# Top-k scores of the second half in bursts over two bank pairs, rope by plane, values dealt between the rows, and q and k loaded with the last score

## The diff under test

- The top-k groups of the second half are made by `bursts` (two scores, then up to four value products) in place of `delayed` (one score, up to two value products). Their scores take banks 4 and 5 and banks 0 and 1 by turns; those of the first half keep 4 and 5.
- The projection around them has banks 2 and 3 instead of 0 to 3. It deals out the value steps between the row items (`odd_rows_values`, till now in the second half only) in place of putting the second column's values at the end, and the load MBL stands at a place between the rows. `odd_rows_values` now deals values in twos.
- Rope by plane, in all four projections: each row item takes one bank for each of its two planes. As soon as a plane is done VectorE multiplies it with cos and sin in one instruction over 128x1024 that reads the plane twice, and its bank is free; before, both planes were multiplied first with cos and then with sin, and both banks came free after the second. The instructions' number and size are the same.
- In the second half's odd projection rows and values have all eight banks, in place of the rows 0 to 5 and the values 6 and 7.
- The load of q and k of the dilated attention is a step of its own (OK), issued with the last score that reads the buffer two head pairs before; v still comes with the last value product (OL). q is loaded ahead of k.

```diff
@@ def odd_rows_values
-            want = 8 + (len(halves) - 8) * items // 16
+            want = 8 + (len(halves) - 8) * items // 16 // 2 * 2
@@ def topk_groups
-    for g in delayed(segs, BEHIND, PAUSE):
+    for g in bursts(segs, 4, 1, NEXA) if h else delayed(segs, BEHIND, PAUSE):
@@ def odd_groups
             out.append(s)
+            if s[0] == "UE" and s[2] == 2 * h + 1 and s[3] == 1 and s[1] + 2 < 8:
+                out.append(("OK", h, s[1] + 2))
             if s[0] == "UV" and s[2] == 2 * h + 1 and s[3] == 1 and s[1] + 2 < 8:
                 out.append(("OL", h, s[1] + 2))
@@ def steps
-    yield ("RING", (0, 1, 2, 3))
-    yield from spread(odd_proj(0, late_norm(5, 0), joined(quarters(("HL", 2, 0), 9, 18, 27, 36), quarters(("HL", 3, 0), 45, 54, 58, 63),
-                                                           {"end": [("MBL", 1)]})), topk_groups(1), 0.05, 0.97)
+    yield ("RING", (2, 3))
+    yield from spread(odd_rows_values(0, late_norm(5, 0), joined(quarters(("HL", 2, 0), 9, 18, 27, 36), quarters(("HL", 3, 0), 45, 54, 58, 63),
+                                                           {40: [("MBL", 1)]})), topk_groups(1), 0.05, 0.97)
     yield ALL
     yield from wout_steps(0, 1, 2)
-    yield ("OL", 0, 0)
-    yield ("OL", 0, 1)
+    for hp in range(2):
+        yield ("OK", 0, hp)
+        yield ("OL", 0, hp)
...
-    yield ("RING", (6, 7), None, (0, 2, 4))
     yield from odd_rows_values(1, late_norm(5, 1), joined(quarters(("HL", 0, 1), 9, 18, 27, 36), quarters(("HL", 1, 1), 45, 54, 58, 63)))
@@ def count
         elif k == "J":
             l, h, m, c, part = s[1:]
-            if part == 0:
-                p = A.next("pair", A.rows)
-                A.take(s, p, p + 1)
-            A.bank[s] = A.bank[s[:5] + (0,)]
+            if part % 2 == 0:
+                A.take(s, A.main())
+            A.bank[s] = A.bank[s[:5] + (part - part % 2,)]
...
-            if part == 3:
-                n = A.up("t2", s)
-                A.up("t1", s)
-                for b in A.bank[s]:
-                    A.give(b, ("t2", n))
+            if part % 2:
+                name = "t2" if part == 3 else "t1"
+                A.give(A.bank[s][0], (name, A.up(name, s)))
...
-            b = 4 if k == "AE" or (s[3] if k == "BE" else n) % 2 == 0 else 0 if k == "BE" else 2
+            b = 4 if (s[3] if k == "BE" else n if k != "AE" or s[1] > 7 else 0) % 2 == 0 else 2 if k in ("RE", "UE") else 0
...
+        elif k == "OK":
+            h, hp = s[1:]
+            A.mark(s, *ROWS_DONE, *ATT_DONE, "mm", "om", "se")
             A.up(f"ol{hp % 2}", s, by=32)
@@ vector engine
-                elif k == "J" and s[5] == 3:
-                    l, h, m, c, _ = s[1:]
-                    n = V("t2", s)
-                    x = pair2(A.bank[s][0])
-                    cos, sin = (rope[c % 2][:, q, :].unsqueeze(1).to_broadcast([128, 2, 512]) for q in range(2))
+                elif k == "J" and s[5] % 2:
+                    l, h, m, c, part = s[1:]
+                    name, tile_of = ("t1", t1) if part == 1 else ("t2", t2)
+                    n = V(name, s)
+                    x = bank(A.bank[s][0]).unsqueeze(1).to_broadcast([128, 2, 512])
...
-                    tt(t1[n % 2][:], x, cos, ALU.mult).then_inc(sems["t1"], 1)
-                    tt(t2[n % 2][:], x, sin, ALU.mult).then_inc(sems["t2"], 1)
+                    tt(tile_of[n % 2][:], x, rope[c % 2][:], ALU.mult).then_inc(sems[name], 1)
@@ sync engine
                     name, x, nt = f"ol{hp % 2}", hp % 2, 1024 * (h + 1)
+                    dma(qO[x][:], qk_d[8 + hp][:, h * 1024:(h + 1) * 1024], name)
                     dma(kO[x][:, 0:nt], qk_d[hp][:, 0:nt], name)
-                    dma(qO[x][:], qk_d[8 + hp][:, h * 1024:(h + 1) * 1024], name)
```

More of the change, by code:

```diff
@@ L190, in first_norm @@
         yield ("SQ", 0, c, k2)
[L193 to L211, removed]
 def odd_rows_values(h, late, spill):
@@ L503, in steps @@
     yield from down_steps(1, 0, 1, 5)
-    yield ("RING", (6, 7), None, (0, 2, 4))
     yield from odd_rows_values(1, late_norm(5, 1), joined(quarters(("HL", 0, 1), 9, 18, 27, 36), quarters(("HL", 1, 1), 45, 54, 58, 63)))
     yield ALL
-    yield ("OL", 1, 0)
-    yield ("OL", 1, 1)
+    for hp in range(2):
+        yield ("OK", 1, hp)
+        yield ("OL", 1, hp)
     yield from wout_steps(1, 0, 6)
@@ L551, in __init__ @@
         self.norm = None
-        self.rows = (0, 2, 4, 6)
         self.turn = {}
@@ L681, in count @@
             A.norm = s[2] if len(s) > 2 else None
-            A.rows = s[3] if len(s) > 3 else [b for b in A.ring if b % 2 == 0]
         elif k == "W":
@@ L976, in count @@
             A.mark(s, *ROWS_DONE, *ATT_DONE, "mm", "om")
+            A.up(f"ov{hp % 2}", s, by=32)
+        elif k == "OK":
+            h, hp = s[1:]
+            A.mark(s, *ROWS_DONE, *ATT_DONE, "mm", "om", "se")
             A.up(f"ol{hp % 2}", s, by=32)
-            A.up(f"ov{hp % 2}", s, by=32)
         elif k == "UF":
@@ L1383, in tensor @@
                     base = N("hn", s)
-                    b = A.bank[s][part // 2]
+                    b = A.bank[s][0]
                     t, = weight_tiles(s)
                     cols = slice((part // 2) * 128, (part // 2) * 128 + 128)
-                    if part == 0:
+                    if part % 2 == 0:
                         banks_free(s)
-                        weights(t)
+                    weights(t)
                     for q in range(4 * (part % 2), 4 * (part % 2) + 4):
@@ L1469, in tensor @@
                     i, j = s[1:]
-                    S = pair2(4)
+                    S = pair2(A.bank[s][0])
                     banks_free(s)
@@ L1491, in tensor @@
                     banks_free(s)
-                    pe.wait_ge(f"ol{hp % 2}", V(f"ol{hp % 2}", ("OL", c // 2, hp)))
+                    pe.wait_ge(f"ol{hp % 2}", V(f"ol{hp % 2}", ("OK", c // 2, hp)))
                     for r in range(4):
@@ L2161, in sync @@
                         dma(MB[h][q][:], mb_d[q][:, h * 1024:(h + 1) * 1024], "mbl")
-                elif k == "OL":
+                elif k == "OK":
                     h, hp = s[1:]
-                    for name in ROWS_DONE + ATT_DONE + ("mm", "om"):
+                    for name in ROWS_DONE + ATT_DONE + ("mm", "om", "se"):
                         sp.wait_ge(name, N(name, s))
@@ L2170, in sync @@
                     name, x, nt = f"ol{hp % 2}", hp % 2, 1024 * (h + 1)
+                    dma(qO[x][:], qk_d[8 + hp][:, h * 1024:(h + 1) * 1024], name)
                     dma(kO[x][:, 0:nt], qk_d[hp][:, 0:nt], name)
-                    dma(qO[x][:], qk_d[8 + hp][:, h * 1024:(h + 1) * 1024], name)
+                elif k == "OL":
+                    h, hp = s[1:]
+                    for name in ROWS_DONE + ATT_DONE + ("mm", "om"):
+                        sp.wait_ge(name, N(name, s))
+                    x, nt = hp % 2, 1024 * (h + 1)
                     v = vs_d[hp][0:nt]
```

## What the kernel has to compute

```python
# D_MODEL 1024, SEQ 2048, two layers; per core x is (2048, 1024)
for i in range(2):
    h = h + 0.5 * swiglu(rms_norm(h, norm_ffn_a[i]), ...)        # d_ff 2816
    hn = rms_norm(h, norm_mix[i])
    mix = even_mixer(hn, ...) if i == 0 else odd_mixer(hn, ...)
    h = h + mix
    h = h + 0.5 * swiglu(rms_norm(h, norm_ffn_b[i]), ...)
    h = h + sigmoid(rms_norm(h, norm_ple[i]) @ ple_gate[i]) * (p[i] @ ple_proj[i])
return rms_norm(h, final_norm)

# even_mixer: 8 heads with an indexer that keeps the top 256 keys of each query
#   (dsa_attention), beside 4 heads of differential attention; q and k with rope
# odd_mixer: q, k, v = split(hn @ w_in, 3); q and k with rope, 16 heads
#   out = dilated_mixture(q, k, v) @ w_out    # windows (128,1), (512,4), (2048,16)

def apply_rope(x, cos, sin):
    x1, x2 = split(x, 2)
    return concatenate([x1 * c - x2 * s, x2 * c + x1 * s])
```

## Where the time went without the edit

| what | value |
|---|---|
| time, median of 3 runs | 3152.36 us (3143.83 to 3196.35) |
| the profiled execution, its own time | 3141.94 us |
| its span, slowest core (core 7) | 3140.4 us |
| spans of the eight cores | 3124.6 to 3140.4 us |
| TensorE matmul busy | 2937.9 us, 94% |
| VectorE busy | 1734.4 us, 55% |
| ScalarE busy | 1391.9 us, 44% |
| GpSimd busy | 389.6 us, 12% |
| TensorE's share of the chain that ended last | 73% |
| VectorE's, ScalarE's, DMA's share of that chain | 12%, 6%, 3% |

### Profiler output for the unedited kernel

The page is one execution under the profiler, slowest core; times in us unless marked ns, Lnnn a source line. Parts: engine busy times, 40 slices in busy tenths (PEclk is TensorE's granted clock), DMA queues, the critical chain, the costliest instruction groups (busy, mean ns, idle before and its releaser), DMA issues.

```text
span 3140.4 us, 40048 instructions; the slowest of 8 cores (3124.6 to 3140.4 us)
## 1 busy us (share of the span) xinstructions
PE 2937.9 (94%) x15216; PEld 1278.7 (41%) x15216; DVE 1734.4 (55%) x2683; ACT 1391.9 (44%) x1890; POOL 389.6 (12%) x710
## 2 busy tenths in 40 slices
PE   7999898989899989999888999899999999999997
PEld 2444333433334433433322444444444445544443
DVE  2114898359789987822389423562127524774216
ACT  2111366645466556667565413652110215863114
POOL 0000033101112211200010000210010001210000
PEclk9999999999999999999999999999999999999999
DMA  7447633457534335452446644645468844667433
GB/s 138 81 91 174 157 72 69 122 133 171 109 60 76 65 48 86 84 114 64 120 101 131 131 81 85 136 90 94 77 136 173 191 81 90 179 154 143 76 62 84
DMA packets 166414, 339.97 MB, mean 108 GB/s; under 512 B 55120, under 2 KB 77392, under 8 KB 166224
## 3 DMA queue, kind: packets, MB, share of 16 engines
q0 software_dynamic: 55168, 189.36, 35.9%
q1 hardware_dynamic: 111056, 148.05, 15.7%
HBM read 463.78 MB, written 62.91 MB: 168 GB/s over the span
## 4 chain that ended last, share of the span: by engine, by line
PE 73%; DVE 12%; ACT 6%; issue 4%; DMA 3%; POOL 0%; SPq 0%; DVEq 0%; ACTq 0%; POOLq 0%
PE pp L1266 73%; DVE hn L1705 3%; ACT eX L1545 2%; DVE I L1705 2%; DVE t L1702 1%; DVE mk L1710 1%; DMA qO<-qk_s 1%; DVE stg L1803 1%; ACT L1545 1%; DVE act L1702 1%; DVE ptmp L1702 1%; DMA QA<-fm_s 1%; ACT rb L1545 1%; DMA h<-xT 1%; DMA fm_s<-stg 1%
## 5 line engine op out<-in xcount | busy, mean ns | idle before, releaser
L1266 PE MATMUL pp<-hn,w 128*128 128x512 bf16 x7232 | 1636.7, 382 | 54.5 <-DVE hn L1705 18.6
L1266 PEld LDWEIGHTS pp<-hn,w 128*128 128x128 bf16 x7232 | 693.5, 98 | 939.7 <-issue 71.2
L1266 PE MATMUL pp<-act,w 128*128 128x512 bf16 x2816 | 650.5, 383 | 12.0 <-DVE act L1702 6.2
L1702 DVE TENSOR_TENSOR act<-sg,pp 128x512 bf16<-128x512 f32 x352 | 239.9, 685 | 635.4 <-PE pp L1266 606.0
L1545 ACT ACTIVATE sg<-pp 128x512 f32<-128x512 f32 x416 | 246.9, 596 | 720.7 <-PE pp L1266 711.4
L1266 PEld LDWEIGHTS pp<-act,w 128*128 128x128 bf16 x2816 | 261.5, 98 | 350.3 <-issue 53.6
L1545 ACT ACTIVATE sq<-h 128x1024 bf16<-128x1024 f32 x144 | 151.6, 1057 | 412.7 <-DVE h L1705 235.2
L1545 ACT ACTIVATE eX<-pp 128x1024 bf16<-128x1024 f32 (+1 forms) x270 | 254.4, 966 | 172.0 <-PE pp L1266 170.7
L1705 DVE SCALAR_TENSOR_TENSOR hn<-h,gsb,rstd 128x512 bf16<-128x512 f32 x256 | 174.7, 746 | 79.6 <-ACT rstd L1545 79.6
L1705 DVE SCALAR_TENSOR_TENSOR h<-pp,h 128x512 f32<-128x512 f32 x128 | 88.2, 689 | 228.4 <-PE pp L1266 227.7
L1705 DVE SCALAR_TENSOR_TENSOR I<-rb,WI,I 128x512 f32<-128x512 f32 (+3 forms) x280 | 187.8, 671 | 21.5 <-ACT rb L1545 14.1
(11 more groups left out here) (115 smaller groups left out, 2232.0 us busy)
## 6 DMA issues: line engine op xcount, KB each, us to landing
w<-ffn_a_wg POOLq DMA_DIRECT2D x44, 512.0 KB, 6.5
w<-ffn_a_wu POOLq DMA_DIRECT2D x44, 512.0 KB, 8.2
w<-ffn_b_wg POOLq DMA_DIRECT2D x44, 512.0 KB, 6.4
w<-ffn_b_wu POOLq DMA_DIRECT2D x44, 512.0 KB, 8.3
w<-ffn_a_wd POOLq DMA_DIRECT2D x32, 512.0 KB, 7.2
hs<-h SPq DMA_DIRECT2D x32, 512.0 KB, 4.8
h<-hs SPq DMA_DIRECT2D x32, 512.0 KB, 8.5
w<-ffn_b_wd POOLq DMA_DIRECT2D x32, 512.0 KB, 7.0
```

The costliest lines, as they stand in the source:

```text
L1266: return pe.op(eng.matmul(out, lhsT=lhsT, rhs=rhs, start=start, stop=stop))
L1702: return dve.op(eng.tensor_tensor(out=out, in0=a, in1=b, op=op))
```

## A guess before measuring

The prediction took TensorE's work and waits to set the end where the change acts most. Its terms, 13 - 6 + 8 + 3 = 18 us plus some 3 us of clock, took 3152.4 us to 3132 us, range 3112 to 3150.

## Timing with the edit

Change in run time: -0.4%.

The kernel after takes 3137.84 us (median of 7 runs) where the kernel before, run beside it, takes 3148.15 us (median of 7). The ratio is 0.996, 95% interval 0.9946 to 0.9975: faster by 0.4%, some 12.6 us of 3152.36 (3152.36 x 0.004), or between 8 and 17 us by the interval.

A forecast was written before the change was run, and what follows sets the result against it.

The forecast's parts named there:

- 13, -6, 8, 3 and 3: Whole kernel: exponential waits gone 13 us, new waits 6, earlier loads 8, rope products 3, clock some 3.
- Earlier loads: Dilated attention of both halves: TensorE's waits for q and k shrink, 7 us saved in one stage, about 1 in the other.
- Waits for exponentials in the top-k attention: Stretch 1550 to 1750 us: two bank pairs and scores in twos remove some 13 us of TensorE's waits.
- The second term: Same top-k stretch: 6 us of new waits, as VectorE is nearly full and may free a bank late.
- two banks for rows: Top-k stage: odd rows and values keep only banks 2 and 3; strongest counter-case about 1 us per row half, ending at 3165 us.
- the 7 us of 13 - 6: Top-k stage: some 13 us of exponential waits removed, against 6 us of new waits.
- Rope by plane in the second even projection: Giving back each plane's bank on its own takes about 3 of TensorE's 6.3 us of waits for rope products.
- The second half's odd projection: Last row stage: weights' transfers already late, 5.7 us; the new order leaves that about even.
- Clock: Some 3 us back, since each long TensorE gap was followed by a lower granted clock, 0.93 in two stretches.

## Looking back

### Why the prediction held within its range, and where its parts failed

The main cause of the gain is the earlier load of q and k for the dilated attention. Put alone into the kernel before, it gave a ratio of 0.9954 (interval 0.9938 to 0.997), and the whole change gives 0.996 (0.9946 to 0.9975). Before, TensorE waited for these loads while the first half's dilated attention ran, 8.8 us in three places on the slowest core and 4.2 to 9.8 us over the cores. With the load issued at the last score that reads the buffer the wait was gone, and the down projection around that attention fell from 129.9 to 120.9 us (mean of eight cores), to 120.6 us with the load alone. On core 7, the slowest before, it fell from 135.0 to 121.1 us: 8.8 us of idle time and 5.1 us of TensorE's busy time, at a granted clock of 1.00 in place of 0.96. So the cores that were slowest gained more here than the mean, which fits that the whole, timed by its slowest core, gained 12.6 us and not 9.0. The Trainium skill ("DMA: Bandwidth & Descriptors", section "Anatomy of one DMA — SWDGE (gpsimd) path") gives a transfer issued by way of GpSimd a fixed cost of about 2 us beside its bytes. These loads are issued by SyncE: the quickest landed in 2.4 us after the change and the slowest in 7.1 us before it, on core 3, so what an early issue hides is a latency that varies.

The predicted time was 3132 us, 20 us under the 3152.36 of before, between 3112 and 3150; measured are 3137.84 us and 12.6 us by the ratio. The direction was right and the gain too large. The range was 38 us wide and held any gain from 2.4 to 40 us, so the time inside it says little of the parts. (The terms 13, -6, 8, 3 and 3 add up to 21 us and 3131.4 us; the 3132 is rounded.)

- **Earlier loads, 8 us expected:** right in cause and near in size. The waits that went are 6.3 us in the mean of the cores and 8.8 us on the slowest, and the two stages with dilated attention gained 9.0 and 0.5 us.
- **Waits for exponentials in the top-k attention, 13 us expected to go against 6 us of new waits:** the first went as said, and further, from 16.5 to 0.5 us. The second term is the step that failed: the new waits were some 20 us (10.1 for VectorE's copies that empty the banks of the value sums, 10.1 more for rope products), and the stage's idle time rose from 25.8 to 28.0 us on core 3. The wait for the sums wasn't thought of at all: a burst order that holds the next block's values for one turn only brings them before VectorE, which has rope sums and a product ahead in its order, has emptied the banks. With the pause made up to two turns this wait fell from 10.1 to 5.2 us and the stretch from the down projection before to the one behind from 380.3 to 376.5 us; with one score at a time it fell to 3.2 us. That two banks for rows would cost waits was seen, and their size missed. VectorE's load has its share: with the masks cut to an eighth the waits for sums and rope products together fell from 23 to 8.3 us and the stretch by 7.5 us, to 372.8 us. How the rest divides between the two banks and VectorE's load stays open; giving the rows four banks, and the scores one pair, took the wait for rope products to 0.2 us, but in a stage 45 us longer.
- **What that stage still gained, 4.7 us:** near the 7 us of 13 - 6, but by luck, since the waits as a whole grew. What shrank is TensorE's busy time, by 5.2 us on core 3, which the prediction had no term for. Rope by plane alone, put into the kernel before, gained 3.4 us there: the 3.3 us wait for a rope product went with 3.2 us of others, and 4.4 us of waits for masked exponentials came in their place. Bursts, two bank pairs and dealt values together added 1.3 us to that. On the two bank pairs single scores gave a stretch of 379.0 us and bursts 380.3, so the bursts as built gained nothing.
- **Rope by plane in the second even projection, 3 us expected:** the wait for rope products fell as expected and further, from 6.3 to 0.4 us, but behind it the wait for the load of QA (queries of the top-k attention, from DRAM) grew from 3.0 to 5.9 us and others with it. All waits in that window add up to 13.9 us before and 13.8 us after, and the stretch stayed at 354.5 against 354.9 us. With a spread of 12 us between cores there, 3 us either way can't be seen.
- **The second half's odd projection, expected even:** 279.9 us became 283.0. With its banks and rope by plane changed but values not in twos it took 279.3 us, and with the early loads alone 280.6; the kernel after and the four made from it took 282.2 to 283.5 us. So some 3 us seem to be lost here. What those five have in common, and neither of the others has, is the values in twos; it was not run alone, so the cause stays open.
- **Clock, 3 us expected back:** it came where the loads' waits went (all cores at 1.00 in that down projection, where before four had 0.96 or 0.97; on the slowest this is the 5.1 us) and was lost again in the top-k stage. There, in the first 50 us after the change, TensorE waited 4.0 us for the norm and soon after 4.5 us for a rope product, and was granted 0.83 and 0.80 in two stretches of 25 us, where before it had 0.86 and 1.00. Over the span the granted clock was 0.981 to 0.987 before and 0.979 to 0.983 after, so as a sum the term failed.

### What to carry to other kernels

Ask of each buffer which read is its last, and issue the next load there: q and k were free one burst before v, and loading them then was, on the slowest core, the gain of the whole change within its interval. When a wait on one engine is removed by taking banks from another use, work out what the loser's banks must stand for: here a released wait of 16 us came back as 20 us of waits for the next engine in line. And a change made of several parts should be timed in parts, as one may carry most of it and another give it back.

### What the runs showed of the hardware

Four score matmuls in a row cost TensorE less than two and two. They contract over 64 partitions each, by turns over the lower and the upper half. Timeline of the kernel before, core 7 (start, length, count at the end):

```profile
1635.91 0.39 PE L1266 MATMUL pp<-QA,KA 64*128 64x512 bf16 x2
1636.23 0.60 PE L1266 MATMUL pp<-eX,VA 128*128 128x512 bf16 x2
```

And of the kernel after, core 2:

```profile
1660.44 0.61 PE L1246 MATMUL pp<-QA,KA 64*128 64x512 bf16 x4
1660.97 1.90 PE L1246 MATMUL pp<-w,hn 128*128 128x512 bf16 x8
```

Two start 0.322 us ahead of what follows, four 0.538 us (medians on core 3 where nothing is waited for): 0.106 us less for each burst than twice two, some 5.3 us over the stage's 50 bursts at full clock. Counted up to the next matmul's start, the score matmuls took 32.5 us of the stage on core 3 before and 29.1 us after, where more of them ran at the lower clock (0.94 granted, and 0.97 before). With the second bank pair but one score at a time they took 33.0 us, and TensorE's busy time was 177.5 us again in place of 172.0. Where the rest of this difference lies, in the value and projection matmuls, isn't traced. The Trainium skill ("TensorE: Matmul & The Clock Gate", section "Part 3: Packing small matmuls — row/col tiling") says that small matmuls placed in different parts of the array run concurrently in it; the pairs of 0.39 us, hardly longer than one matmul of 512 columns at 0.38 us, agree. This smaller busy time is why the stage got no longer while its waits grew.
